# A decoder layer on eight cores: the output weights of the second feed-forward layer load behind the attention tiles, closer together

**Profile.** The page is one execution under the profiler, slowest core; times in us unless marked ns, Lnnn a source line. Parts: engine busy times, 40 slices in busy tenths (PEclk is TensorE's granted clock), DMA queues, the critical chain, the costliest instruction groups (busy, mean ns, idle before and its releaser), DMA issues.

```text
span 1347.9 us, 20897 instructions; the slowest of 8 cores (1332.0 to 1347.9 us)
## 1 busy us (share of the span) xinstructions
PE 1296.8 (96%) x6642; PEld 618.0 (46%) x6642; DVE 638.9 (47%) x920; ACT 330.1 (24%) x737; POOL 244.5 (18%) x439
## 2 busy tenths in 40 slices
PE   5999999999999999999998989999899999999996
PEld 4444445455444444444444444444334444444443
DVE  2311135611111556488787898666333552212355
ACT  1112210122223004535363553332111001111000
POOL 2533100000000102132333432222210000000000
PEclk9999999999999999999999999999999999999999
DMA  8899986587665875543677579899995225443031
GB/s 160 122 155 176 141 146 145 127 160 130 122 126 109 148 192 122 139 106 98 134 188 223 150 169 225 147 186 162 141 204 105 94 79 141 74 83 63 15 111 63
DMA packets 124025, 181.34 MB, mean 135 GB/s; under 512 B 79376, under 2 KB 83472, under 8 KB 121360
## 3 DMA queue, kind: packets, MB, share of 16 engines
q0 software_dynamic: 25632, 88.16, 39.9%
q1 hardware_dynamic: 98000, 90.79, 26.9%
q10 hardware_dynamic: 288, 1.05, 0.3%
HBM read 199.30 MB, written 39.39 MB: 177 GB/s over the span
## 4 chain that ended last, share of the span: by engine, by line
PE 87%; DMA 7%; issue 2%; DVE 2%; ACT 1%; POOL 0%; DVEq 0%; POOLq 0%; ACTq 0%; SPq 0%
PE ps L431 85%; DMA arena<-wf_in 4%; DMA arena<-arena 2%; DMA arena<-x 1%; PE ps L439 1%; DMA wvps<-arena 0%; DVE arena L533 0%; DVE arena L1167 0%; PE ps L1318 0%; PE ps L1242 0%; PE ps L1276 0%; DVE arena L558 0%; PE ps L1321 0%; DVE arena L598 0%; ACT arena L1541 0%
## 5 line engine op out<-in xcount | busy, mean ns | idle before, releaser
L431 PE MATMUL ps<-arena 128*128 128x512 bf16 (+2 forms) x6086 | 1266.8, 370 | 22.9 <-DMA arena<-wf_in 9.2
L431 PEld LDWEIGHTS ps<-arena 128*128 128x128 bf16 x6086 | 585.6, 98 | 682.5 <-issue 36.9
L759 DVE SCALAR_TENSOR_TENSOR arena<-arena,ps 128x512 bf16<-128x512 f32 x176 | 121.0, 687 | 385.3 <-PE ps L431 380.9
L735 ACT ACTIVATE arena<-ps 128x512 f32<-128x512 f32 x132 | 78.9, 598 | 318.6 <-PE ps L431 318.6
L533 DVE SCALAR_TENSOR_TENSOR arena<-arena,ps 128x512 f32<-128x512 f32 x127 | 86.8, 683 | 95.7 <-PE ps L431 95.0
L806 POOL DMA_DIRECT2D arena<-wf_in x87 | 47.4, 545 | 452.2 <-PE ps L431 423.1
L594 DVE SCALAR_TENSOR_TENSOR arena<-arena 128x1024 f32<-128x1024 f32 x63 | 80.8, 1282 | 62.3 <-POOL arena L573 62.3
L558 DVE BATCH_NORM_STATS2 arena<-arena 128x6 f32<-128x512 f32 x126 | 87.2, 692 | 16.7 <-DVE arena L533 16.1
L571 POOL TENSOR_SCALAR arena<-arena 128x1 f32<-128x1 f32 x64 | 18.7, 292 | 359.8 <-DVE arena L564 359.6
L598 DVE SCALAR_TENSOR_TENSOR arena<-arena 128x1024 f32<-128x1024 f32 x63 | 81.5, 1294 | 1.5 <-DVE arena L594 1.3
L740 ACT ACTIVATE arena<-ps 128x512 f32<-128x512 f32 x44 | 26.3, 598 | 152.6 <-PE ps L431 152.6
(11 more groups left out here) (120 smaller groups left out, 482.8 us busy)
## 6 DMA issues: line engine op xcount, KB each, us to landing
arena<-wf_in POOLq DMA_DIRECT2D x87, 512.0 KB, 7.6
resid<-arena SPq DMA_DIRECT2D x48, 512.0 KB, 5.1
arena<-resid SPq DMA_DIRECT2D x48, 512.0 KB, 4.7
arena<-wf_out POOLq DMA_DIRECT2D x44, 256.0 KB, 13.5
out<-arena SPq DMA_DIRECT2D x15, 512.0 KB, 2.7
arena<-x SPq DMA_DIRECT2D x14, 512.0 KB, 5.6
arena<-lngb POOLq DMA_DIRECT2D x10, 512.0 KB, 12.2
arena<-wmi POOLq DMA_DIRECT2D x4, 1024.0 KB, 21.3
```

Source lines behind the costliest of these rows:

```text
L431: ins = e.matmul(out, l, r, start=(i == 0), stop=(i == n - 1))
L735: e.activation(sg[n % 2], ps(key), AF.Silu).then_inc(free(key), 1)
L759: e.scalar_tensor_tensor(H[:, hslot(f, j), tg * TG:(tg + 1) * TG], sg[n % 2], factor, ps(uk), ALU.mult, ALU.mult).then_inc(free(uk), 1)
```

**Starting point.**

| what | before |
|---|---|
| median of 3 runs | 1339.98 us (1338.3 to 1341.72) |
| the profiled execution: span of its slowest core, core 2 | 1347.9 us (cores: 1332.0 to 1347.9) |
| TensorE busy in that span | 1296.8 us (96%) |
| loads of input weights, both layers (L806) | 87 issues, 512 KB each, median 7.6 us from issue to landing |
| loads of output weights, both layers (L818) | 44 issues, 256 KB each, median 13.5 us from issue to landing |
| chain of work that ended last | TensorE 87%, DMA 7%, issue 2%, VectorE 2% |

**Task.**

```python
D_FF = 2816
def _swiglu(h, w_in, w_out):
    gate, up = jnp.split(h @ w_in, 2, axis=-1)
    return (jax.nn.silu(gate) * up) @ w_out

def reference(...):
    h = x
    h = _layernorm(ALPHA * h + 0.5 * _swiglu(h, w_ffn1_in[l], w_ffn1_out[l]), ln1_g[l], ln1_b[l])
    h = _layernorm(ALPHA * h + _parallel_mixer(h, ...), ln2_g[l], ln2_b[l])
    h = _layernorm(ALPHA * h + _memory_attention(h, mem, ...), ln3_g[l], ln3_b[l])
    h = _layernorm(ALPHA * h + 0.5 * _swiglu(h, w_ffn2_in[l], w_ffn2_out[l]), ln4_g[l], ln4_b[l])
```

**Patch.** The planned times of the 22 output loads of the second layer change. Before, the first 18 stood 6.9 us apart from 9 us after F2, beside the last attention tiles, and the last four 7.6 us apart from 130 us after it. Now all 22 stand 4.2 us apart from 78 us after F2, which is behind the last attention tile in the plan. The first half's output products are planned from 175 us after F2; the last load moves from 153 to 166 us. The waits stay as they were.

```diff
                 if f == 0:
                     yield F1 + 12.0 + 5.0 * j
                 else:
-                    yield F2 + WO2 + 6.9 * j if j < 18 else max(t_res(47, 1), F2 + 130.0) + 7.6 * (j - 18)
+                    yield F2 + 78.0 + 4.2 * j
                 if f == 1 and j in (0, 18):
                     res_done(e, 31 if j == 0 else 47)
                 e.dma_start(out=wo[:, j, :], in_=wf_out_d[f][:, j * D:(j + 1) * D]).then_inc(sem(f"f{f}_wo"), 16)
```

**Predicted.** TensorE was taken as the bound up to about 950 us, then waiting on full DMA engines; 16.4 us of moved loads, less 5.1 us of room and 5 to 6 us of emptier queue, add about 5 us: 1345 us, range 1336 to 1354.

**After the run.** The kernel now needs 0.91% more time.

The change made the kernel slower: the ratio to the kernel before is 1.0091, with a 95% interval of 1.0058 to 1.0124. The executions compared took 1349.71, 1353.82 and 1355.43 us, beside 1338.12 to 1341.72 us before (median 1339.54 us, six executions); the two medians alone would give 1.0107, inside the interval. Three more executions of the changed kernel, 1504.68 to 1594.07 us, had one die at a lower granted clock and are left out. The execution profiled took 1349.71 us; its cores span 1340.2 to 1348.2 us, and the slowest is core 6.

What follows compares the result with a forecast made beforehand.

Steps and rivals of the forecast that it cites:

- the change removes no bytes: Second-layer output loads: ten of 22 move behind 940 us, from where TensorE waited for nothing to where DMA engines are full.
- The waits, foreseen as 5 to 6 us added: Behind the attention tiles: what is left of the moved loads' queue time, 5 to 6 us, becomes TensorE waits.
- 16.4 us of loads: Weight queue: ten more output loads of 256 KB, 1.64 us each at about 160 GB/s, hold it 16.4 us.
- 5.1 us of room: DMA engines up to 1030 us: the free 17% of 30 us, 5.1 us, absorbs part of the moved loads.
- an emptier queue at the start: Start of the stretch behind the attention tiles: the emptier weight queue offsets an estimated 5 to 6 us.
- Where the waits would come: Input blocks queue behind more output blocks; the last three output loads go out only about 14 us before the first product.
- the sum's end: TensorE's path: all the remaining waits lie on it, so about 5 us are added, giving 1345 us.
- The starting point: Kernel before, behind the attention tiles: TensorE waits 8.8 us for input weights in four waits, the longest 5.7 us.
- The way to the other side: Output loads beside attention tiles clog transposes and cause the backlog; without them the 8.8 us mostly vanish: 1334 us; faster 0.15.

**Why the prediction had the direction right and the size too small.**

The main cause is that the output weights now share a stretch with the input weights, the DMA engines have no room left in it, and the last output weights land late. Nine output loads more, 21 instead of 12 on the slowest cores, go out behind 940 us. From 970 to 1030 us the weight queue holds the DMA engines 94 to 99% of the time on the eight cores instead of 72 to 77%, and on all eight TensorE waits 4.2 to 7.1 us for the last output weights before the first output product, where no core waited before. With the bytes of these loads halved, and order and planned times kept, that wait is gone on every core and the kernel takes 1.0001 times the kernel before; the changed kernel takes 1.0091 times (interval 1.0058 to 1.0124).

- That the change removes no bytes and moves loads from a stretch where TensorE waited for nothing into one where the DMA engines were full: right, as far as 1000 us. In the mean of the eight cores the DMA share of before was 1.06 from 940 to 970 us, 1.03 from 970 to 1000 us and 0.62 from 1000 to 1030 us. The change took it from 1.05 to 0.87 from 910 to 940 us, with nothing gained there, and filled the last 30 us to 1.00.
- The waits, foreseen as 5 to 6 us added (16.4 us of loads less 5.1 us of room and an emptier queue at the start): on the mean core of the two profiled executions the waits on both kinds of weights rose by 5.9 us, from 3.0 to 8.9. That the sum came so near is in part luck. Its room of 5.1 us was read on core 2, whose DMA engines were the fullest of all from 1000 to 1030 us (0.83); the mean of the cores, 0.62, leaves 11.3 us, and with it the same sum would have come to about nothing. The room was also counted up to 1030 us, while the mean core of the changed kernel was through with its last step at 1022.5 us; how much of the room could be used, no run shows.
- Where the waits would come, partly: the last output loads were named rightly, and all of the added wait fell on them. Input blocks waited in the mean 3.2 us beside 3.0. That the two kinds of wait trade places was seen when the last output load was issued one input load earlier, with all loads still behind the tiles: no wait on output weights, 6.2 us on input weights, a ratio of 1.0047.
- The step that failed is the sum's end, "about 5 us are added". It counted the waits and not what follows them: after the wait on output weights TensorE runs at 1.2 GHz instead of 2.4 for 2.7 to 6.0 us on the eight cores, which loses about half of that, 2.2 us in the mean. The granted clock was 0.50 from 1030 to 1036 us on the slowest core. The Trainium skill, "TensorE: Matmul & The Clock Gate", Part 1, states that the array's clock stands at half until activity releases it; the trace agrees. The books of the mean core of the two profiled executions close with it: its span rose from 1337.9 to 1344.5 us, by 6.6 us; it ended the last step 1.5 us earlier (1022.5 against 1024.0 us, by the input load that GpSimd issues behind it), waited 5.8 us for output weights and lost 2.2 us to the clock.
- The starting point was read wrongly too. The forecast took the 8.8 us of waits on the slowest core of one profiled execution of before as the usual state, while in the same profile three cores waited for no weights at all, and that execution was a long one. Its mean core took 1337.9 us; in 23 executions measured later it took 1333.3 to 1336.4 us, 1334.9 us in the mean. In the three executions of the changed kernel that were compared the mean core took 1344.5 us, the profiled one, to 1347.2 us, 1346.3 us in the mean. So the mean core lost some 11.4 us, close to the measured 12 us (0.91% of 1340 us), of which the two profiles divide 6.6 us. The other 4.8 us lie in executions that were not profiled, and their cause stays open. That the kernel before usually waits less than 3.0 us is likely and not shown: the kernel with only the last four loads late, which is as fast, waited 1.1 us on the mean core.
- The way to the other side, that the output loads clog the transposes and cause the backlog, was half true. With those loads gone, the transposes issued from 850 to 940 us landed in 5.5 to 6.3 us instead of 6.9 to 9.8 (medians of the eight cores). But the waits on input weights did not shrink in the mean, and the late loads did not fit.
- Lateness alone was no cause: with only the last four loads in their new place and the first 18 as before, the kernel took 0.9999 times the kernel before (0.9973 to 1.0025), and no core waited over 1.1 us for output weights.

The measured 1353.8 us lies only 0.2 us inside the stated range of 1336 to 1354 us; the forecast moved 5 us where the kernel moved 12 by the ratio and 14 by the medians.

**What to carry to other kernels.**

Before loads are moved to where they are needed, add up the bytes of all queues in the stretch that they move into, up to their first use, and hold them against the DMA share of that stretch: in the full queue here, issuing one load earlier made another one late. In this kernel the stretch in which TensorE never waited was the better place for weights that are needed all at once, even though the DMA share there was already about 1. Price a wait of several microseconds on TensorE with the slow clock after it (here 2.2 us on top of 5.8), and read waits and room on all cores, and the spans of more than one execution, not the slowest core of one.

**What was not expected of the hardware.**

- From 850 to 940 us the DMA share beside the attention tiles was 1.02 to 1.15 on the slowest core of the kernel before. An input load landed there in 6.3 to 17.2 us, and TensorE waited for none of them: full engines cost nothing there.
- The cores that reached the first output product first, core 1 and core 7 of the changed kernel, waited longest for it, 6.9 and 7.1 us; they alone had not waited for input weights. They ended the last step 6.7 us ahead of the mean of the other six and started the product 5.1 us ahead, so the wait took back 1.6 us of their lead.
- The transposes landed sooner, 5.5 to 6.3 us instead of 6.9 to 9.8, without the output loads beside them, though they run on another queue. The 31.8 us of the last two on the slowest core before were no rule: behind 940 us the medians of the cores were 12.0 to 31.8 us before and 14.3 to 23.2 us after.
